# Attention values of two tiles at once with V as weights, and a head's result turned back by TensorE, in a hybrid encoder on one core

**Trace summary.** One profiled execution on the slowest core, in us unless ns is written; L12 is line 12 of the kernel. 1 busy time (PEld: TensorE's weight loads), 2 busy tenths in 40 slices (PEclk: granted clock), 3 DMA queues, 4 the chain that ended last, 5 costly groups with the idle time before them and its releaser, 6 DMA issues.

```text
span 978.7 us, 12963 instructions
## 1 busy us (share of the span) xinstructions
PE 966.7 (99%) x4684; PEld 796.8 (81%) x4684; DVE 850.8 (87%) x1157; ACT 464.0 (47%) x735; POOL 379.5 (39%) x333
## 2 busy tenths in 40 slices
PE   9999999999999999999999999999999999999998
PEld 7887888777887878888888888988888888888887
DVE  6696898999777999999989888779898988989883
ACT  6445655667456253452544534465345253452520
POOL 6941453344462828457534000551340413405000
PEclk9999999999999999999999999999999999999999
DMA  7343210200241433323333250303342333332202
GB/s 264 88 109 106 66 65 2 65 22 22 69 169 44 149 110 96 120 86 108 108 96 120 65 174 21 130 4 126 89 127 86 108 107 88 115 100 87 86 1 86
DMA packets 50967, 90.13 MB, mean 92 GB/s; under 512 B 8268, under 2 KB 9560, under 8 KB 50904
## 3 DMA queue, kind: packets, MB, share of 16 engines
q1 hardware_dynamic: 45456, 89.14, 28.6%
q10 hardware_dynamic: 5448, 0.17, 0.3%
HBM read 87.20 MB, written 2.10 MB: 91 GB/s over the span
## 4 chain that ended last, share of the span: by engine, by line
PE 63%; DVE 5%; POOL 2%; issue 1%; ACT 1%; POOLq 0%; DVEq 0%; ACTq 0%
PE bank L1718 32%; PE pair L1718 30%; POOL s_nsum L768 1%; DVE s_acc L1483 1%; DVE s_lbB_lo L1231 1%; DVE s_lt_lo L1231 1%; DVE s_w_lo L1204 1%; DVE s_acc L1552 0%; DVE s_s_raw L1468 0%; PE bank L2077 0%; DVE s_u_raw L1450 0%; PE pair L2065 0%; DVE s_hT_lo L1432 0%; POOL s_lt L794 0%; ACT s_hT_hi L1043 0%
## 5 line engine op out<-in xcount | busy, mean ns | idle before, releaser
L794 POOL TENSOR_TENSOR s_lt<-s_lbB,s_lbB 128x1024 f32<-128x1024 f32 x14 | 34.5, 2466 | 262.3 <-PE pair L1718 164.0
L1204 DVE TENSOR_TENSOR s_w_lo<-s_raw,s_w_hi 128x1024 fp32r<-128x1024 f32 x72 | 125.4, 1762 | 3.5 <-ACT s_w_hi L873 3.5
L1231 DVE TENSOR_TENSOR s_lbB_lo<-s_lbB,s_b_hi 128x1024 fp32r<-128x1024 f32 x64 | 121.3, 1920 | 0.0
L895 ACT ACTIVATE s_b_hi<-s_lbB 128x1024 fp32r<-128x1024 f32 x64 | 67.2, 1054 | 77.0 <-POOL s_lbB L794 34.1
L1718 PE MATMUL bank<-s_hT_hi,s_w_hi 128*128 128x512 f32 x256 | 100.3, 392 | 0.0
L1718 PE MATMUL pair<-s_hT_hi,s_w_hi 128*128 128x512 f32 x256 | 100.2, 391 | 0.0
L1718 PE MATMUL bank<-s_hT_hi,s_w_lo 128*128 128x512 f32 x256 | 99.7, 390 | 0.0
L1718 PE MATMUL bank<-s_hT_lo,s_w_hi 128*128 128x512 f32 x256 | 99.7, 389 | 0.0
L1718 PE MATMUL pair<-s_hT_hi,s_w_lo 128*128 128x512 f32 x256 | 99.7, 389 | 0.0
L1718 PE MATMUL pair<-s_hT_lo,s_w_hi 128*128 128x512 f32 x256 | 99.7, 389 | 0.0
L1063 ACT ACTIVATE s_u_raw<-s_u_raw 128x512 f32<-128x512 f32 x64 | 40.4, 632 | 112.1 <-DVE s_u_raw L1450 112.1
(11 more groups left out here) (269 smaller groups left out, 2708.4 us busy)
## 6 DMA issues: line engine op xcount, KB each, us to landing
s_raw<-in_mlp_w SPq DMA_DIRECT2D x64, 512.0 KB, 3.7
s_lbB<-in_mlp_w SPq DMA_DIRECT2D x64, 512.0 KB, 3.3
s_raw<-in_attn_w_qkv SPq DMA_DIRECT2D x24, 512.0 KB, 4.2
s_raw<-in_attn_w_o SPq DMA_DIRECT2D x8, 512.0 KB, 3.2
s_x_nat<-in_x SPq DMA_DIRECT2D x4, 512.0 KB, 6.2
out<-s_acc SPq DMA_DIRECT2D x7, 256.0 KB, 2.0
s_raw<-in_pool_w SPq DMA_DIRECT2D x4, 256.0 KB, 2.8
out<-s_acc SPq DMA_DIRECT2D x2, 128.0 KB, 1.8
```

The source lines that it names most:

```text
L794: g.tensor_tensor(w2_raw[n][:], w2_raw[one][:], w2_raw[two][:], ALU.subtract).then_inc(t_done, 1)
L895: a.activation(b_hi[home][:], w2_raw[n][:], ACT.Copy).then_inc(w2_hi_done, 1)
L1204: v.tensor_tensor(w_lo[slot][:, cols], raw[k][:], f32(w_hi[slot][:, cols]), ALU.subtract)\
L1231: v.tensor_tensor(w2_lo[n][:], w2_raw[n][:], f32(b_hi[home][:]), ALU.subtract).then_inc(w2_lo_done, 1)
```

**Starting point.**

| | us |
|---|---|
| median of 3 runs | 981.86 (980.97 to 982.65) |
| the profiled execution | 980.41 |
| its span, first to last instruction | 978.7 |
| TensorE busy | 966.7 (99%) |
| VectorE busy | 850.8 (87%) |
| ScalarE busy | 464.0 (47%) |
| GpSimd busy | 379.5 (39%) |

**Task.**

```python
qkv = h @ w_qkv                       # 8 heads: q, k as 2 maps x 64, v 128 wide
q = partial_rope(rmsnorm(q, q_gain), cos, sin); k = ...
def attend_block(q_blk):              # 128 queries
    s = jnp.einsum('mbhqd,mbhkd->mbhqk', q_blk, k).astype(jnp.float32) * scale
    p = jax.nn.softmax(s, axis=-1)
    a = p[0] - lam * p[1]
    return jnp.einsum('bhqk,bhkv->bhqv', a.astype(v.dtype), v)
o = rmsnorm(o, sub_gain) * (1.0 - lambda_init)   # per head, over its 128 values
return o @ w_o
x = x + y;  h = rmsnorm(x);  x = x + jnp.square(jax.nn.relu(h @ w1)) @ w2
```

**Modification.**

1. **Values.** `values` is now called in even steps only, for two tiles 2p and 2p+1 in step 2p+4. V's high and low parts are the weights, and the two turned maps move as 256 columns: `three` for each of four key blocks, twelve matmuls. The main part and the corrections are summed in the bank itself, and the result comes out with values in partitions and queries in columns. `o_keep` and its semaphore go.
2. **A third slot.** `aT_hi` and `aT_lo` have three slots instead of two, since two tiles wait for their values while a third is turned. `oc` shrinks to one buffer, and `ov` is new.
3. **Turning back.** In step 4h+7 ScalarE copies bank 5 to `ov`, TensorE turns it back by four transposes into bank 4 (`turn_back`), and ScalarE copies the bank to `oc` and squares it to `osq`. GpSimd's square goes.
4. **Moved.** VectorE's reduction and `o_v` move from the end of step 4h+7 to step 4h+8, behind the two maxima and ahead of the mix factor. TensorE's turn of the result moves to the end of step 4h+8, behind filler and values. The split of the turned result moves to the start of ScalarE's step 4h+9 and, on VectorE, behind the maxima. Two parts of `W_O_PARTS` move by a step. In step 35 two of four column blocks' parts go ahead of the turning back and two behind it.

```diff
-    ((20, (0, 1)), (21, (2, 3))),
-    ((19, (0, 1)), (22, (2, 3))),
+    ((20, (0, 1)), (22, (2, 3))),
+    ((19, (0, 1)), (21, (2,)), (22, (3,))),
...
+BACK = {NT * h + 7: h for h in range(NH)}
...
-                return aT_hi[:, n % 2, :], aT_lo[:, n % 2, :]
+                return aT_hi[:, n % 3, :], aT_lo[:, n % 3, :]
...
-                if i >= 7 and (i - 7) % NT == 0:
-
-                    h = (i - 7) // NT
-                    pool.wait_ge(o_kept, 2 * h + 2)
-                    if h:
-                        pool.wait_ge(o_v_done, h)
-                    g.tensor_tensor(osq[:], oc[:, h % 2, :], oc[:, h % 2, :], ALU.mult).then_inc(o_squared, 1)
...
-                    if n >= 2:
-                        act.wait_ge(pv_done, n - 1)
+                    if n >= 3:
+                        act.wait_ge(pv_done, (n - 3) // 2 + 1)
...
+            def keep_values(h):
+
+                act.wait_ge(pv_done, 2 * h + 2)
+                if h:
+                    act.wait_ge(back_turned, h)
+                a.activation(ov[:], bank[5][:], ACT.Copy).then_inc(ov_kept, 1)
+
+            def keep_back(h):
+
+                act.wait_ge(back_turned, h + 1)
+                if h:
+                    act.wait_ge(side_turned, SIDE_NO["o", h - 1] + 1)
+                    act.wait_ge(o_v_done, h)
+                a.activation(oc[:], bank[4][:], ACT.Copy).then_inc(back_kept, 1)
+                a.activation(osq[:], bank[4][:], ACT.Square).then_inc(o_squared, 1)
...
             for i in range(LAST + 1):
+                if i in BACK:
+                    keep_values(BACK[i])
+                if EXTRA.get(i - 1, "q")[0] == "o":
+                    keep_turn(*EXTRA[i - 1])
...
-                if i in EXTRA:
+                if i in EXTRA and EXTRA[i][0] != "o":
                     keep_turn(*EXTRA[i])
+                if i in BACK:
+                    keep_back(BACK[i])
...
-                if i >= 5 and i % 2 and (i - 5) // 2 < 2 * NH:
-                    o_keep((i - 5) // 2)
...
+                if EXTRA.get(i - 1, "q")[0] == "o":
+                    turn_lo(*EXTRA[i - 1])
+                if i >= 8 and (i - 8) % NT == 0:
+
+                    h = (i - 8) // NT
...
+            def turn_back(h):
+
+                pe.wait_ge(ov_kept, h + 1)
+                pe.wait_ge(side_lo_done, SIDE_NO[("k", h + 2) if h < NH - 2 else ("o", h - 1)] + 1)
+                for t in range(NT):
+                    n = NT * h + t
+                    first_slot = min(n % 3, (n ^ 1) % 3)
+                    col = (t // 2 * 2 + (n % 3 != first_slot)) * P
+                    last = nc.tensor.transpose(bank[4][:, t * P:(t + 1) * P], ov[:, col:col + P], ident[:])
+                last.then_inc(back_turned, 1)
...
-                    mm(bank[5][:, main:main + 2 * VD], aT_hi[:, i % 2, keys], val[half][:, :, k, cols],
-                       start=k == 0, skip_group_check=True)
-                    last = mm(bank[5][:, main:main + VD], aT_lo[:, i % 2, keys], val[half][:, 0, k, cols],
-                              stop=k == NT - 1, skip_group_check=True)
+                    v_hi, v_lo = (val[half][:, part, k, cols] for part in range(2))
+                    last = three(dst, v_hi, v_lo, aT_hi[:, s0:s1 + 1:s1 - s0, keys], aT_lo[:, s0:s1 + 1:s1 - s0, keys],
+                                 k == 0, k == NT - 1)
...
-                values_first = not now and 3 <= i < STEPS
-                if values_first:
-                    values(i - 3)
-                if i in EXTRA and i < STEPS:
+                values_first = not now and i < STEPS
+                valued = i % 2 == 0 and 4 <= i < STEPS + 4
+                if valued and values_first:
+                    values(i // 2 - 2)
+                if i in EXTRA and EXTRA[i][0] != "o":
                     turn(*EXTRA[i])
-                if 3 <= i < STEPS + 3 and not values_first:
-                    values(i - 3)
+                if i == STEPS + 3:
+                    w_o_rest((0, 1), (6,))
+                if i in BACK:
+                    turn_back(BACK[i])
+                if valued and not values_first:
+                    values(i // 2 - 2)
...
-                if i in EXTRA and i >= STEPS:
+                if i in EXTRA and EXTRA[i][0] == "o":
                     turn(*EXTRA[i])
```

More of the change, by code:

```diff
@@ L1354, in maxima @@
                     v.tensor_reduce(nmax[:, i % 2, m:m + 1], bank[m][:], AX.X, ALU.max, negate=True).then_inc(max_done, 1)
-            def o_keep(n):
-                h, pair = divmod(n, 2)
-                dve.wait_ge(pv_done, 2 * n + 2)
-                if h >= 2 and pair == 0:
-                    dve.wait_ge(side_turned, SIDE_NO["o", h - 2] + 1)
-                v.tensor_reduce(oc[:, h % 2, 2 * pair * VD:(2 * pair + 2) * VD].rearrange("p (t d) -> p t d", t=2),
-                                bank[5][:].rearrange("p (t m d) -> p t d m", t=2, m=2), AX.X, ALU.add)\
-                    .then_inc(o_kept, 1)
             def mix_root(i):
@@ L1396, in _ @@
                     maxima(i)
-                if 1 <= i <= STEPS:
-                    mix_factor(i - 1)
-                if 2 <= i < STEPS + 2:
-                    turn_lo("map", i - 2)
-                if 1 <= i <= STEPS:
-                    combine(i - 1)
-                if i >= 7 and (i - 7) % NT == 0:
-                    h = (i - 7) // NT
+                if EXTRA.get(i - 1, "q")[0] == "o":
+                    turn_lo(*EXTRA[i - 1])
+                if i >= 8 and (i - 8) % NT == 0:
+                    h = (i - 8) // NT
                     mine = lsum[:, NT * h:NT * h + NT, 0]
@@ L1412, in _ @@
                     v.scalar_tensor_tensor(o_v[:], o_ss[:], 1.0 / VD, o_sq[:], ALU.mult, ALU.add).then_inc(o_v_done, 1)
+                if 1 <= i <= STEPS:
+                    mix_factor(i - 1)
+                if 2 <= i < STEPS + 2:
+                    turn_lo("map", i - 2)
+                if 1 <= i <= STEPS:
+                    combine(i - 1)
                 for f in range(F_V):
@@ L1763, in turn @@
                     pe.wait_ge(o_normed, n + 1)
-                    src = [oc[:, n % 2, t * P:(t + 1) * P] for t in range(NT)]
+                    src = [oc[:, t * P:(t + 1) * P] for t in range(NT)]
                 else:
@@ L1773, in turn @@
                     k = SIDE_NO[what, n]
+                    if what == "o":
+                        pe.wait_ge(o_squared, n + 1)
                     if k:
@@ L1830, in scores, with values @@
                 last.then_inc(scored, 1)
[L1832 to L1834 removed]
+            def values(p):
+                h, late = divmod(p, 2)
                 half = h // (NH // 2)
[L1836 to L1837 removed]
+                pe.wait_ge(turn_lo_done, 2 * p + 2)
+                if not late:
                     pe.wait_ge(v_lo_done, NT * (half + 1))
[L1839 to L1840 removed]
+                    if h:
+                        pe.wait_ge(ov_kept, h)
                 cols = slice(h % 4 * VD, (h % 4 + 1) * VD)
[L1842 removed]
+                dst = bank[5][:, late * 2 * P:(late + 1) * 2 * P]
+                s0, s1 = sorted((2 * p % 3, (2 * p + 1) % 3))
                 for k in range(NT):
                     keys = slice(k * P, (k + 1) * P)
[L1846 to L1849 removed]
+                    v_hi, v_lo = (val[half][:, part, k, cols] for part in range(2))
+                    last = three(dst, v_hi, v_lo, aT_hi[:, s0:s1 + 1:s1 - s0, keys], aT_lo[:, s0:s1 + 1:s1 - s0, keys],
+                                 k == 0, k == NT - 1)
                 last.then_inc(pv_done, 1)
@@ L1918, in _ @@
                 if i == STEPS + 3:
-                    w_o_rest(range(4), (6,))
+                    w_o_rest((2, 3), (6,))
                     pe.wait_ge(y_kept, NC)
                     w_o_rest((6, 7), (4, 5, 6))
-                if i in EXTRA and i >= STEPS:
+                if i in EXTRA and EXTRA[i][0] == "o":
                     turn(*EXTRA[i])
```

25 lines of the change are left out of this document (10 added, 15 removed).

**After the run.** The kernel needs nearly the same time, 0.33% more.

| | before | after |
|---|---|---|
| median | 981.75 (7 runs, 980.97 to 982.65) | 984.87 (7 runs, 984.18 to 985.15) |
| ratio | | 1.0033, 95% interval 1.0022 to 1.0043 |
| span of the profiled execution | 978.7 | 983.1 |
| from the scores of step 1 of the attention loop to the end | 895.2 | 898.7 |

What follows compares the result with a forecast made beforehand. Attention's first half bound by TensorE's issue, its second by TensorE and VectorE in turn. Issue -4.3, waits 13.6 against 5.9 (+7.7), net +3.4: 985.3 us; own range 983.0 to 987.5, full range 978.5 to 990.

Steps and rivals of the forecast that it cites:

- Part 1: Values on TensorE: twelve 256-column matmuls for two tiles, .12 us each, take 7.8 us off; bounds 6.0 to 9.9.
- Part 2: Turning back on TensorE: four added 128 x 128 transposes a head, .11 us each, cost 3.5 us; bounds 3 to 5.
- Part 4: Steps 4h+8: TensorE waits for the head's result, whose sum of squares now stands behind both maxima; 7.0 us in sum.
- I take +2.8, so s+5.9: Steps 4h+8: from o_v to the result's turn, ready 5.9 us after the step's first scores matmul; bounds 5.5 and 6.4.
- Part 5: Odd steps, now without values: TensorE's work falls under the 3.58 us shortest step, in 21, 25 and 27; waits 2.5 us.
- Part 6: Values blocks no longer cover the splits after q's turn: waits in steps 18, 14 and 19, 3.0 us in sum.
- Part 7: GpSimd's later sums meet VectorE's mix and combine; the map's turn waits in steps 22, 26 and 30, 1.1 us.
- TensorE's idle time from 182 us on: Sign to look for: above the 4.9 us of before by some 6, otherwise the forecast's sum is wrong.
- (a): Rival: waits overlap rather than add and stay at 5.9, only -4.3 counts: 977.6; half of it, 980; chance .25.
- (b): Rival, break-even: result's turn ready at s+5.5 with a power of 1.02 us, no GpSimd-VectorE meetings: 981.4; chance .12.
- (c): Rival, slower: power takes 1.93 us in every head beside VectorE's combine, turn at s+6.4: 989.9; chance .12.
- (d): Rival: by the page's matmul gap rule the values gain nothing, the -7.8 is lost: 993.1; chance .01.

Runs made afterwards that it cites:

- x2: Changed kernel with GpSimd's power of a head's variance computed twice, one behind the other, output unchanged; 996.10 us, ratio 1.0145.
- x5: Changed kernel with V's second half split ahead of the turned q and k on ScalarE and VectorE; 985.10 us, ratio 1.0027.
- x7: Changed kernel with GpSimd's residual sums cut to 4 of their 512 columns, the power in place; 984.89 us, ratio 1.0024.
- x3: Changed kernel with two output projection parts moved, one from step 22 to 20, one from 23 to 24; 982.91 us, ratio 1.0013.
- x8: Changed kernel with 16 transposes of the unit matrix in step 24, ahead of the wait for the head's result; 984.91 us, ratio 1.0027.
- x4: Changed kernel with output projection matmuls put ahead of the last two heads' result turns, twelve in step 32, nine in 36; 985.79 us, ratio 1.0041.
- x1: Changed kernel with GpSimd's power of a head's variance left out, so the output differs; 982.68 us, ratio 1.0007.

**Why the prediction was right, and where it was not.**

**Part 1, values: right.** -7.8 forecast; all blocks from start to start, waits taken off, are 31.6 before and 23.7 after, -7.9.

**Part 2: half right.** +3.5 forecast, about +3.7 measured for the turns back. Missed beside it: the turn of the result is now last in its step and carries the passage to the scores, .53 us instead of .35, six times .18, 1.1 us. Net issue is -3.1 and not -4.3.

**Part 4: mechanism right, size too large.** It is what decides, as x2 shows by doubling a piece of it. The step that failed is "I take +2.8, so s+5.9": the turn is ready at s+5.4, below the lower bound of 5.5. I took the mean of the powers in the earlier trace rows, 1.36 us; after the change they are 1.02 in seven of eight heads. Waits 5.1 and not 7.0, with none in steps 12 and 16. (By its own arrival times, 5.9 less 5.6, 4.3, 3.5 and 4.9, the forecast's waits add up to 7.4 and not 7.0.)

**Part 5: too large.** Step 21 fell to 3.65 as said; step 25 is 3.66 where the clock stays, and step 27 3.69. Against their own work that is 1.0, .35 and .4, 1.8 and not 2.5.

**Part 6: size right, reason incomplete.** 2.9 of 3.0 in steps 14, 18 and 19, but x5 shows that the order of the splits isn't the cause in step 14. A wait of .5 in step 8 was not forecast: its filler waits for ScalarE's copy of a bank, which now stands behind the copy and the square of the head's result.

**Part 7: too large.** .5, by x7.

**Missing: the clock.** 1.2 us in step 25, in most executions.

From the scores of step 1 on the trace gives +3.5: -3.1 of issue, and so +6.6 of waits and clock where I had +7.7. That the sum came out so close is partly luck: too little issue time (1.2) and no clock (1.2), against waits set some 2.3 too high. The named waits after (5.1, 1.8, 2.9, .5, .5) and the clock come to 12.0, less the 5.9 of before +6.1; .5 us I have not placed. One of the signs that the prediction named did not show: TensorE's idle time from 182 us on is 7.3 us, 2.4 above the 4.9 of before and not some 6. Idle time in that table misses part of each wait, as it counts from a matmul's modelled end (1.07 us in step 20 where the starts give 1.24), and holds nothing of the slow clock; how much of the gap that makes is open. Of the rivals, (a) is refuted: the new waits don't overlap with others, x3 and x8 show steps 20 and 24 to be as long as the chain. (b) had the readiness right, 5.5, and the break-even wrong, since it left out what part 2 and the clock cost. (c) didn't happen: the power takes 1.02 us beside VectorE's combine. (d) is refuted by the matmuls' .12 us from start to start and the 7.9 us that the values gave.

**What to carry to other kernels.**

Saving TensorE's instructions pays only where TensorE is what ends the step. Here 3.1 us were saved, and a result that used to be reduced a step earlier was put into a step too short for it. Before such a move, add up the chain from its last input and compare it with the work that stands ahead of its consumer, step by step; where the step is short, fill it, since what goes in is free (x3), but look first at what the filler had been covering (x4). And expect a shorter chain to start other engines earlier: x1 lost 3.5 of its 5.5 us to sums that began 1.1 us sooner.
